# The first block's weight pieces in another order: query, key and value together, the modulation's later chunks among the attention heads

### Which function is being tuned?

```python
def first_block(x, c, w_ada, b_ada, ..., w_in, ret_decay_fwd, ret_decay_bwd, w_out, w_router, ...):
    mod = jax.nn.silu(c) @ w_ada[l] + b_ada[l]                    # 1024 -> 6 * 1024
    shift_m, scale_m, gate_m, shift_f, scale_f, gate_f = ...       # the six parts of mod
    h = rmsnorm(x, g_pre_mix[l]) * (1.0 + scale_m) + shift_m
    proj = h @ w_in[l]                                             # 1024 -> 3072
    rq, rk, rv, rg, aq, ak, av = jnp.split(proj, split_at, axis=-1)
    y_ret = silu(rg) * bidirectional_retention(rq, rk, rv, ...)    # 4 heads
    y_att = ... dilated_attention(aq, ak, av, ...) ...             # 8 heads
    mixed = jnp.concatenate([y_ret, y_att], axis=-1) @ w_out[l]
    x = x + gate_m * rmsnorm(mixed, g_post_mix[l])
    h = rmsnorm(x, g_pre_ffn[l]) * (1.0 + scale_f) + shift_f
    moe = expert_choice_moe(h, w_router[l], ...)                   # 16 experts
    x = x + gate_f * rmsnorm(moe, g_post_ffn[l])
...
x = second_block(x, ...)                                           # two layers
```

### What was edited?

The six projection pieces follow one another in the ring as single halves. The sixteen later chunks of the modulation stand behind the halves of the retention pieces: 2, 2, 2 and 10. TensorE multiplies them in heads 0 to 5 (2, 2, 2, 2, 4, 4) instead of 4 before the query product, 4 before the value product, 3 before the heads and 5 in heads 1 and 4. VectorE's bias additions for the second and third group of chunks move with them: the second from before the copy of the value piece to behind the copy of the retention value, the third behind the last retention weight.

```diff
 IN_PIECES = [("ak", 2048), ("aq", 1536), ("av", 2560), ("rqk", 0), ("rv", 512), ("rg", 1024)]
-ADA_AFTER = (4, 4, 3, 3, 2, 0)
+ADA_AFTER = {("rqk", 0): 2, ("rqk", 1): 2, ("rv", 0): 2, ("rv", 1): 10}
...
-            for (name, col), n in zip(IN_PIECES, ADA_AFTER):
+            for name, col in IN_PIECES:
                 for half in range(2):
-                    fill(POS_IN[name] + half, w_in[:, 4 * half:4 * half + 4, col:col + 512])
+                    fill(POS_IN[name, half], w_in[:, 4 * half:4 * half + 4, col:col + 512])
+                    for _ in range(ADA_AFTER.get((name, half), 0)):
+                        ada_fill(i)
+                        i += 1
                 small_fills(name)
-                for i in range(i, i + n):
-                    ada_fill(i)
-                i += n > 0
...
             for done, b, dst in ((2, 0, aqT), (3, 2, av)):
                 dve.wait_ge(S["piece_done"], done)
-                if done == 3:
-                    dve.wait_ge(S["late_full"], 112)
-                    ada_row(1, b_late[:, 0, :])
...
             att_scores(5)
+            dve.wait_ge(S["late_full"], 112)
             dve.wait_ge(S["piece_done"], 5)
             dve.run(V.tensor_copy, rv.rearrange("p a n -> p (a n)"),
                     PS[:, 0:2, :].rearrange("p b n -> p (b n)")).then_inc(S["in_copied"], 1)
+            ada_row(1, b_late[:, 0, :])
             att_scores(6)
             dve.wait_ge(S["decay"], RET_H)
             ret_weight(0)
             ret_weight(1)
-            ada_row(2, b_late[:, 1, :])
             att_scores(7)
             ret_weight(2)
             ret_weight(3)
+            ada_row(2, b_late[:, 1, :])
...
-            ada_products(8, 4)
             for half in range(2):
                 in_columns("aq", 0, half)
             piece_end()
-            ada_products(12, 4)
             for half in range(2):
                 in_rows("av", 2, half)
             piece_end()
...
             att_s(0)
             att_s(1)
-            ada_products(16, 3)
             pe.wait_ge(S["in_copied"], 2)
             for h in range(ATT_H):
...
                 if h == 0:
                     in_columns("rqk", 0, 0)
+                    ada_products(8, 2)
                 elif h == 1:
                     in_columns("rqk", 0, 1)
                     piece_end()
-                    ada_products(19, 3)
+                    ada_products(10, 2)
                 elif h == 2:
                     pe.wait_ge(S["cols_copied"], 2)
                     in_rows("rv", 0, 0)
+                    ada_products(12, 2)
                 elif h == 3:
                     in_rows("rv", 0, 1)
                     piece_end()
+                    ada_products(14, 2)
                 elif h == 4:
-                    ada_products(22, 2)
                     pe.wait_ge(S["in_copied"], 3)
                     ret_s(0)
                     ret_s(1)
+                    ada_products(16, 4)
                 elif h == 5:
                     for g in (2, 3):
                         pe.wait_ge(S["ret_w"], g - 1)
                         ret_s(g)
+                    ada_products(20, 4)
```

More of the change, by code:

```diff
@@ L50 @@
 IN_PIECES = [("ak", 2048), ("aq", 1536), ("av", 2560), ("rqk", 0), ("rv", 512), ("rg", 1024)]
-ADA_AFTER = (4, 4, 3, 3, 2, 0)
+ADA_AFTER = {("rqk", 0): 2, ("rqk", 1): 2, ("rv", 0): 2, ("rv", 1): 10}
 POS_IN, POS_ADA, _pos = {}, list(range(KT)), KT
[L53 to L56, removed]
+for _name, _ in IN_PIECES:
+    for _half in range(2):
+        POS_IN[_name, _half] = _pos
+        _pos += 1
+        POS_ADA += range(_pos, _pos + ADA_AFTER.get((_name, _half), 0))
+        _pos += ADA_AFTER.get((_name, _half), 0)
 assert len(POS_ADA) == ADA_SLOTS
@@ L1451, in in_half @@
             def in_half(name, half):
-                full(POS_IN[name] + half)
-                return [(k, slot(POS_IN[name] + half, 4, 512)[:, k % 4, :]) for k in range(4 * half, 4 * half + 4)]
+                full(POS_IN[name, half])
+                return [(k, slot(POS_IN[name, half], 4, 512)[:, k % 4, :]) for k in range(4 * half, 4 * half + 4)]
             def in_columns(name, bank, half):
```

### What did one profiled run look like?

How to read it: one execution, slowest core, us unless ns; L and a number is a source line. 1 busy time by engine, 2 the same in 40 slices (tenths; PEclk the granted TensorE clock), 3 DMA queues, 4 the chain that set the end, 5 groups by cost and what they waited for, 6 DMA issues and landing times.

```text
span 2510.9 us, 33702 instructions
## 1 busy us (share of the span) xinstructions
PE 1969.8 (78%) x12491; PEld 1370.5 (55%) x12491; DVE 926.8 (37%) x1310; ACT 656.9 (26%) x921; POOL 40.4 (2%) x69
## 2 busy tenths in 40 slices
PE   7887765555565665556999987899989998789998
PEld 4554311111111111111899865799879987668996
DVE  1134000000000000000766655566656666466765
ACT  2011000000000000000544543444444444434443
POOL 0000000000000000000000000000000000000000
PEclk8897878877788778777999997899999999889999
DMA  9872799999999999999555531355535554234551
GB/s 345 314 285 85 325 428 427 428 428 427 428 426 428 428 428 427 427 428 402 175 188 197 178 109 61 132 185 182 186 104 199 175 187 151 84 113 140 200 192 59
DMA packets 172854, 659.78 MB, mean 263 GB/s; under 512 B 10003, under 2 KB 106044, under 8 KB 141764
## 3 DMA queue, kind: packets, MB, share of 16 engines
q1 hardware_dynamic: 169740, 652.03, 67.1%
q10 hardware_dynamic: 2376, 3.03, 0.5%
q0 software_dynamic: 624, 3.16, 0.3%
HBM read 655.55 MB, written 2.64 MB: 262 GB/s over the span
## 4 chain that ended last, share of the span: by engine, by line
issue 77%; PE 15%; DVE 3%; DMA 2%; ACT 1%; POOL 1%; POOLq 0%; SPq 0%; ACTq 0%; DVEq 0%; PEldq 0%; PEld 0%
PE PS L1709 11%; DMA ring<-in_w_ada 2%; PE PS L1460 1%; DVE units L198 1%; DVE arena L198 1%; PE PS L1420 1%; PE PS L1469 1%; POOL arena L571 0%; ACT arena L198 0%; DVE hn L198 0%; SPq L433 0%; DMA mod_rows<-wide 0%; ACT units L198 0%; PE PS L1501 0%; POOLq L598 0%
## 5 line engine op out<-in xcount | busy, mean ns | idle before, releaser
L1709 PE MATMUL PS<-hT_split,units 128*128 128x256 f32 x4416 | 553.7, 285 | 9.9 <-DVE hT_split L198 8.1
L1709 PEld LDWEIGHTS PS<-hT_split,units 128*128 128x128 f32 x4416 | 546.7, 193 | 20.3 <-DVE hT_split L198 11.1
L198 DVE TENSOR_TENSOR units<-ring,units 128x1024 fp32r<-128x1024 f32 (+2 forms) x384 | 466.4, 1215 | 236.8 <-ACT units L198 207.2
L198 ACT ACTIVATE units<-ring 128x1024 fp32r<-128x1024 f32 (+2 forms) x384 | 404.2, 1053 | 515.3 <-PE PS L1709 497.0
L198 DVE SCALAR_TENSOR_TENSOR arena<-arena,PS 128x512 f32<-128x512 f32 (+1 forms) x52 | 41.1, 791 | 823.5 <-ACT arena L198 511.9
L1671 PE MATMUL PS<-moe_ring,arena 128*32 128x512 f32 x1280 | 214.1, 808 | 152.9 <-DMA moe_ring<-in_w_gate_e 73.0
L1709 PE MATMUL PS<-units,hT_split 128*128 128x512 f32 (+2 forms) x1344 | 316.6, 397 | 18.1 <-DVE hT_split L198 18.0
L198 ACT ACTIVATE arena<-PS 32x256 f32<-32x256 f32 (+4 forms) x135 | 66.8, 495 | 977.4 <-PE PS L1679 324.8
L1709 PEld LDWEIGHTS PS<-units,hT_split 128*128 128x128 f32 x1344 | 258.8, 196 | 68.1 <-issue 11.0
L1709 PE MATMUL PS<-units,hid_split 128*128 128x512 f32 x1056 | 255.8, 392 | 0.0
L1671 PEld LDWEIGHTS PS<-moe_ring,arena 128*32 128x32 f32 x1280 | 41.7, 131 | 317.4 <-DMA moe_ring<-in_w_gate_e 114.4
(11 more groups left out here) (197 smaller groups left out, 1066.6 us busy)
## 6 DMA issues: line engine op xcount, KB each, us to landing
moe_ring<-in_w_gate_e SPq DMA_DIRECT2D x48, 2048.0 KB, 25.8
ring<-in_w_down_e SPq DMA_DIRECT2D x48, 2048.0 KB, 27.1
ring<-in_ffn_wi SPq DMA_DIRECT2D x88, 1024.0 KB, 5.4
ring<-in_w_up_e SPq DMA_DIRECT2D x32, 2048.0 KB, 26.1
moe_ring<-in_w_up_e SPq DMA_DIRECT2D x32, 2048.0 KB, 26.3
ring<-in_ffn_wo SPq DMA_DIRECT2D x44, 1024.0 KB, 4.9
ring<-in_w_in SPq DMA_DIRECT2D x40, 1024.0 KB, 5.4
ring<-in_w_gate_e SPq DMA_DIRECT2D x16, 2048.0 KB, 26.9
```

Of the source, the lines that this page charges most:

```text
L198: return instruction(*args, **kwargs)
L1709: passes = [mm(out, lhs[i], rhs[j], start=start and i + j == 0, stop=stop and i == 1, **flags) for i, j in ((0, 0), (0, 1), (1, 0))]
```

### How fast was the old version?

| What | Value |
|---|---|
| time, median of 3 runs | 2504.7 us (2504.56 to 2510.8) |
| profiled execution, its own time | 2512.7 us |
| profiled execution, span | 2510.9 us |
| TensorE busy, multiplications | 1969.8 us, 78% of the span |
| VectorE and ScalarE busy | 926.8 and 656.9 us, 37% and 26% |
| moved by DMA | 659.78 MB, mean 263 GB/s |
| landing of a 1 MiB piece of `w_in`, median | 5.4 us |

### What was expected?

From the key product's end to the heads' end TensorE was taken to set the time, except for late pieces. Waits of 11.6 us less a new 3.8 us save about 8 us, giving 2496.8 us, range 2491.5 to 2502.5.

### What happened to the run time?

The kernel needs nearly the same time, 0.21% less.

| What | Before | After |
|---|---|---|
| time, median of 12 runs each | 2509.01 us (2504.56 to 2518.91) | 2504.14 us (2502.14 to 2505.3) |
| ratio of the times, 95% interval | | 0.9979 (0.9969 to 0.9988): 3.0 to 7.8 us less, middle 5.3 |
| profiled execution, time and span | 2512.7 and 2510.9 us | 2505.3 and 2503.5 us |

The pair of profiled executions lies 7.4 us apart, more than the middle of the timed runs: the one of before is 3.7 us above its median, the one of after 1.2 above.

What follows compares the result with a forecast made beforehand.

Steps and rivals of the forecast that it cites:

- The waits that go: Before the heads: value product's 5.73 us wait, about 2.1 us low clock, landing waits of chunks 16 to 18; together about 11.6 us.
- The new wait: After the value product nothing covers the first softmax, so TensorE stands some 3.8 us, taken off the saving.
- If chunks 12 to 23 land in time: Among the heads: condition on the 8 us saving; slots come free as heads consume earlier pieces, chunks estimated to land just ahead.
- Whatever the first block saves should reach the end whole: Ahead of the experts: their prefetch is already full and waits for the routing, 240 to 260 us moving 1 GB/s.
- the sum of 8: Whole saving before the experts: 11.6 us of waits and low clock less 3.8 us of new softmax wait, about 8 us.
- The way to slower: Heads 2 to 5: three chunk groups each stand a 5.4 us landing, 16 us against 8 saved, 2513 us; slower chance 0.08.

### Why was the prediction right in its direction and too low in its time?

The time fell, by a ratio of 0.9979 (0.9969 to 0.9988), or 3.0 to 7.8 us. The prediction said faster, by about 8 us, and 2496.8 us; 2504.14 us was measured, outside its range of 2491.5 to 2502.5. The gain of 0.21% is one of the outcomes within 0.3%, to which it gave a chance of 0.40, against 0.52 for a larger gain.

**The main cause.** Before the change the value piece of the input projection was fetched (issued at 63 and 70 us) while a write of 1.5 MiB from ScalarE to DRAM, issued at 53 us and busy until about 91 us, ran on another DMA queue; TensorE stood 5.73 us for it. The change issues the query and value pieces at 27 to 38 us, ahead of that write, and fetches beside it only pieces and modulation chunks that TensorE wants at 88 us or later. That the write made the value piece late was shown by moving nothing but the write behind the heads in the old order: the piece's first half landed 11.3 us after its issue instead of 16.9, the wait fell from 5.73 to 0.70 us, the heads began at 93.0 instead of 104.5 us (1.4 us of this was there ahead of the write), and the ratio was 0.9965 (0.9953 to 0.9977). That is at least as much as the change brought: the two intervals overlap, but all six executions (2497.5 to 2501.8 us) lie below all twelve of the changed kernel (2502.1 to 2505.3). That the change gains in the same way is read from its issue times and from the waits that went. Whether the changed order keeps an advantage once the write is out of the way was not tried.

**The waits that go: the terms right, their cause wrong.** The prediction counted 11.6 us of waits and low clock to go, and in the profiles they went: the value product stands for nothing and takes 14.00 us instead of 16.26, and the chunks ahead of the heads are gone from there. But it put the value piece's wait down to the four modulation chunks fetched ahead of it. With these chunks fetched to half their size in the old order the wait was 6.73 us, so halving their bytes did not shorten it. And with the value piece fetched ahead of them in the old order, the heads began at 104.1 us as before, since the chunks now stood 6.6 us in all, fetched beside the write in its place; the time did not change (ratio 1.0001). Read from one wait in the timeline, "what is ahead of it in its queue" was the near guess; the other queue had to be looked at.

**The new wait: right.** About 3.8 us were predicted for the first softmax, which nothing covers any more; it is 3.69. Not counted was the low clock behind it (granted clock 0.50 from 84.9 to 88 us, and the first half of the retention's query and key product, which follows, takes 8.63 us where 7.17 were measured with TensorE kept busy through the wait). But the old order had a loss of the same kind there, 9.38 us, also at 0.50, so it nets to a gain of 0.8 us.

**"If chunks 12 to 23 land in time": not the last.** The prediction put nothing into its sum for late chunks, on the estimate that they land just ahead. TensorE stands 2.55 us for the last of them in the changed kernel, and 2.5 to 4.3 us in three variants that fetch the last ten chunks in the same order. Its fetch can only be issued once the heads have released a slot, and lands 10.6 us later. The 2.55 us are also not simply lost: with the chunks fetched to half their size in the changed order the wait fell to 0.95 us, and the time stayed (ratio 0.9981), as a later wait on VectorE's rows, ahead of the output projection, grew from 0.37 to 2.65 us.

**"Whatever the first block saves should reach the end whole": right.** From the first expert to the end of the span the profiled executions of before, of after and of the write moved take 2249.2, 2249.6 and 2249.1 us, though their first experts begin at 261.7, 253.9 and 246.7 us.

**The step that failed: the size, and what it was taken from.** The predicted time is a base of 2504.7 us, the median of three executions, less waits that were read in another one, the profiled execution of 2512.7 us. Twelve executions of the kernel before have a median of 2509.01 us and reach from 2504.56 to 2518.91 us: two of the three were the fastest of the twelve, and the profiled one was 3.7 us above the median. Of the 7.3 us by which the time was missed, 4.3 are the base and 3.0 the saving (about 8 us predicted, 4.9 between the medians). From 2509.0 the same saving would have given 2501 us. How large the waits are in an execution near the median is not shown.

In the pair of profiles the sum of 8 came out (7.8 us at the first expert, 7.4 in the time), but in part by luck. The 2.55 us for the last chunk were left out of it, and so were gains of about the same size: 0.7 us that lie ahead of the first product that the change moves, 1.2 us of a wait for VectorE ahead of the retention's product that went, and the 0.8 us behind the first softmax.

**The way to slower** (three groups of chunks among the heads each standing a whole landing of 5.4 us) did not come; one chunk stood for half of that.

### What carries over to other kernels?

When a fetched piece lands late, look at every DMA queue of that stretch before blaming what stands ahead of it in its own: here the piece waited beside a write whose data is first read at 224 us, some 130 us after it ended, and moving that write gained at least as much as reordering the weights. A reordering that gains may do so by getting out of the way of such a transfer, so ask what else is in flight at the old and the new place. Take the waits and the base from the same execution, or from enough runs to know how far executions differ.

### What did the runs show of the hardware?

One write of 1.5 MiB from eight partitions to DRAM, in 1024 packets of 1.5 KB, took some 35 us beside the weights (55 to 91 us), and about as long, some 32 us (160 to 192), with little beside it. From 173.5 to 179 us it ran alone: it moved 51 GB/s, and the mean busy share of the 16 DMA engines was 0.46, as much as 7 engines kept busy (an estimate from that share). The Trainium skill, "DMA: Bandwidth & Descriptors", section "Rules for kernel authors", says that a transfer whose outermost dimension has a size below 16 stays on at most that many engines; this write's outermost dimension is 8. The share of 0.46 agrees with that, but the records name no engine.

Beside this write a half of the value piece (1 MiB) landed 16.9 us after its issue, without it 11.3 us. The busy share does not show the loss: from 74 to 80 us, while TensorE stood for that half, it was 1.03, as in the same stretch with the write moved, but 319 GB/s were moved instead of 416. With the chunks ahead fetched to half their size the share fell to 4 to 6 tenths in several slices while the piece was awaited. That the piece's packets then waited on the engines that the write uses is not shown.

Executions scatter, and not by one cause that these runs show: 2504.6 to 2518.9 us for the kernel before, 2502.1 to 2505.3 for the changed one, but 2501.5 to 2511.1 for the changed order with its small transfers late. That the write causes the wide scatter was not tested.
